# Keys and cached keys in a turned layout, and the top-k searches over five fewer projection units

**Profile.** The page is one execution under the profiler, slowest core; times in us unless marked ns, Lnnn a source line. Parts: engine busy times, 40 slices in busy tenths (PEclk is TensorE's granted clock), DMA queues, the critical chain, the costliest instruction groups (busy, mean ns, idle before and its releaser), DMA issues.

```text
span 789.8 us, 13435 instructions
## 1 busy us (share of the span) xinstructions
PE 725.2 (92%) x5291; PEld 640.8 (81%) x5291; DVE 563.0 (71%) x1048; ACT 394.7 (50%) x653; POOL 49.2 (6%) x39
## 2 busy tenths in 40 slices
PE   6999999999999899989999999999789999999940
PEld 6989999999999899977778989987677777777620
DVE  4144967788884999777753466474887998898647
ACT  4347762467525432255556532310327888888611
POOL 0000000000000000000000000000010111010465
PEclk8999999999999999999999999999979999999965
DMA  8332121121223324144020693660649999999883
GB/s 243 109 115 64 55 97 55 55 88 52 85 85 110 107 95 127 54 159 167 16 70 31 224 368 96 154 234 27 249 156 304 373 374 369 393 365 391 230 175 120
DMA packets 95233, 131.06 MB, mean 166 GB/s; under 512 B 10721, under 2 KB 77281, under 8 KB 95169
## 3 DMA queue, kind: packets, MB, share of 16 engines
q1 hardware_dynamic: 87712, 106.98, 40.5%
q0 software_dynamic: 3360, 12.06, 6.0%
q10 hardware_dynamic: 4096, 11.14, 3.6%
HBM read 111.13 MB, written 18.89 MB: 165 GB/s over the span
## 4 chain that ended last, share of the span: by engine, by line
PE 68%; DVE 14%; ACT 6%; DMA 5%; issue 4%; POOL 1%; SPq 1%; ACTq 0%; DVEq 0%; POOLq 0%
PE pp L868 27%; PE pw L1219 11%; PE pp L1066 5%; PE pp L1242 5%; PE pp L848 3%; PE pw L926 2%; ACT w_hi L1325 2%; DVE w_lo L1792 2%; PE pw L1035 2%; PE pw L1015 2%; PE pp L999 2%; PE pp L1205 1%; DMA Gt<-ye_d,deste 1%; DMA xtok<-in_x_sample_dram 1%; PE pp L824 1%
## 5 line engine op out<-in xcount | busy, mean ns | idle before, releaser
L868 PE MATMUL pp<-x_hi,w_hi 128*128 128x288 f32 (+1 forms) x608 | 187.6, 309 | 4.6 <-DVE w_lo L1792 3.2
L868 PE MATMUL pp<-x_lo,w_hi 128*128 128x288 f32 (+1 forms) x608 | 179.2, 295 | 0.0
L868 PE MATMUL pp<-x_hi,w_lo 128*128 128x288 f32 (+1 forms) x608 | 179.1, 295 | 0.0
L868 PEld LDWEIGHTS pp<-x_hi,w_hi 128*128 128x128 f32 (+1 forms) x608 | 114.6, 189 | 12.6 <-issue 9.6
L868 PEld LDWEIGHTS pp<-x_lo,w_hi 128*128 128x128 f32 (+1 forms) x608 | 113.6, 187 | 0.2
L868 PEld LDWEIGHTS pp<-x_hi,w_lo 128*128 128x128 f32 (+1 forms) x608 | 113.4, 186 | 0.0
L1792 DVE TENSOR_TENSOR w_lo<-w_raw,w_hi 128x2048 fp32r<-128x2048 f32 (+1 forms) x30 | 67.1, 2235 | 33.3 <-ACT w_hi L1325 33.1
L2285 DVE TENSOR_TENSOR glo<-wgu,ghi 128x1024 fp32r<-128x1024 f32 x64 | 76.7, 1219 | 1.7 <-ACT ghi L1602 1.5
L1602 ACT ACTIVATE ghi<-wgu 128x1024 fp32r<-128x1024 f32 x64 | 65.6, 1055 | 0.0
L1726 POOL DMA_INDIRECT xg<-x_d,stok x16 | 17.8, 1110 | 694.4 <-DVE stok L2335 578.3
L1325 ACT ACTIVATE w_hi<-w_raw 128x2048 fp32r<-128x2048 f32 (+1 forms) x30 | 56.0, 1865 | 5.0 <-ACT gring L1361 4.1
(11 more groups left out here) (359 smaller groups left out, 1620.9 us busy)
## 6 DMA issues: line engine op xcount, KB each, us to landing
w_raw<-in_w_in_dram SPq DMA_DIRECT2D x23, 1024.0 KB, 5.3
wgu<-in_w_gate_dram SPq DMA_DIRECT2D x16, 1024.0 KB, 12.5
wgu<-in_w_up_dram SPq DMA_DIRECT2D x16, 1024.0 KB, 14.7
wd<-in_w_down_dram SPq DMA_DIRECT2D x16, 1024.0 KB, 13.5
ye_d<-ysb ACTq DMA_DIRECT2D x14, 448.0 KB, 6.6
gates_d<-gring ACTq DMA_DIRECT2D x16, 288.0 KB, 2.1
w_raw<-in_w_out_dram SPq DMA_DIRECT2D x4, 1024.0 KB, 6.5
gates_early<-gates_d SPq DMA_DIRECT2D x4, 576.0 KB, 4.0
```

The costliest lines, as they stand in the source:

```text
L868: mm = pe.matmul(pp[0:wide, b, 0:HT], lw, rx, start=(k == 0 and y == 0), stop=(k == last and y == 2))
```

**Old kernel.**

- median of 3 runs: 792.02 us (791.45 to 792.83)
- the profiled execution's own span: 789.8 us
- TensorE busy, of the span: 725.2 us (92%)
- VectorE busy: 563.0 us (71%)
- ScalarE busy: 394.7 us (50%)
- chain that ended last: PE 68%, DVE 14%, ACT 6%, DMA 5%
- granted TensorE clock, 225 to 345 us: 1.00
- turning of the cached index keys on TensorE: at 39.41 us, 0.22 us of the chain
- turning of cached keys (2 times) and new keys (5 times): from 278.18 to 298.75 us, 0.44 us of the chain each
- closing of tile 1's choice on VectorE, with its last pick: 261.16 to 266.09 us
- closing of tile 2's choice on VectorE: 292.68 to 297.04 us
- VectorE idle for ScalarE's norms: 245.65 to 256.48 us
- TensorE idle for the low part of the first query group: 2.01 us, to 276.36 us

**Computes.**

```python
hq, hf, hi, hg, aq, ak, av, iq, ik, iw, g_hg, g_att = split_in(x @ w_in)
k_a = ak.reshape(B, T, ATT_HEADS, ATT_DIM)               # an output: new_k
k_all  = concatenate([past_k, k_a], axis=1)              # sample only
ki_all = concatenate([past_ki, ik], axis=1)
s_idx = einsum('bthd,bsd->bths', qi, ki_all) * IDX_SCALE
score = where(admissible, einsum('bth,bths->bts', wi * IDX_W_SCALE, relu(s_idx)), -inf)
top_val, top_idx = top_k(score, topk)                    # 128 keys; 80 for the sample
logits = einsum('bthd,btjhd->bthj', q, k_all[top_idx]) * ATT_SCALE
o_att = softmax(logits) @ v_all[top_idx]
```

**Patch.** The host lays the cached keys and cached index keys with the depth on the rows, so that they are loaded straight into `kcT` and `kicT`; the new keys are stored from `ka` as they lie, in one transfer, and the host turns them. The turnings on TensorE, their copies on ScalarE and the five "kt" units are gone. The list is five units shorter between unit 49 and the attention, so 31 places are there for 32 picks: `pick_at` now holds lists, unit 49 has two picks, and pick n (from 1 on) stands at unit 48 + n. Before, the picks 0 to 7 stood at units 49 to 56, 8 and 9 at 58 and 59, 10 to 15 at 60 to 65.

```diff
@@ -54,7 +54,7 @@
 SCORED = (3, 4, 2, 1)
-CHUNKS = {"kt": 1, "br": 4}
+CHUNKS = {"br": 4}
 
@@ -112,9 +112,6 @@
         group("in", C_AQ + GW * j, GW, halves("aq", 2 * j, 2 * j + 1))
-    after = [n + 1 for n, u in enumerate(units) if u[1] == "aq"]
-    for i in range(NT):
-        units.insert(after[i + 1] + i, (None, "kt", 0, i))
     for j in range(2):
@@ -143,8 +140,6 @@
     put(step(UNITS + 2), ("norms", 0))
-    for j in range(2):
-        put(8 * unit_of["aq", 0, 0] + 8 * j + 4, ("cache", j))
     for a in range(NA + AHEAD + 2):
...
@@ -277,7 +272,6 @@
         ki2 = ia("ki2", [P, T])
-        kic = ia("kic", [P, 2, 2, ID])
         kicT = ia("kicT", [P, PAST])
@@ -291,9 +285,7 @@
         vc = aa("vc", [P, 2, 512])
-        kc = Area(aa.at)("kc", [P, 2, 512])
         Lm = aa("Lm", [P, RING, 512])
-        ktok = aa("ktok", [P, 2, 512])
         PT = aa("PT", [P, PTS, 4, P])
...
@@ -633,8 +623,7 @@
 
-            for dup in range(2):
-                sp.dma_start(kic[:, :, dup, :], cache_idx_k[0, 0].rearrange("(j p) d -> p j d", p=P)).then_inc(s_kic, 16)
+            sp.dma_start(kicT[:], c_idx).then_inc(s_kic, 16)
             sp.dma_start(reset[:], c_reset).then_inc(s_const, 16)
...
@@ -661,13 +650,13 @@
                     sp.wait_ge(s_y, 1)
-                    sp.dma_start(kc[:], cache_k[0, 0].rearrange("(j p) h d -> p j (h d)", p=P)).then_inc(s_kc, 16)
+                    sp.dma_start(kcT[:], c_keys).then_inc(s_kc, 16)
                     sp.dma_start(vc[:], cache_v[0, 0].rearrange("(j p) h d -> p j (h d)", p=P)).then_inc(s_kc, 16)
                 if g == units[unit_of["av", 0, 0]][0]:
-                    for i in range(NT):
-                        emptied(sp, unit_of["kt", 0, i])
-                        dst = nk_p[0, 0, i * P:(i + 1) * P] if i < 4 else nk_s[0, 0]
-                        sp.dma_start(dst.rearrange("s h d -> s (h d)"), ktok[0:ROWS[i], i % 2, :]).then_inc(s_kst[i % 2], 16)
+                    for c in range(4):
+                        for half in range(2):
+                            emptied(sp, unit_of["ak", c, half])
+                    sp.dma_start(nk, ka[:]).then_inc(s_kst, 16)
                 if g == units[AT0][0] + 2:
...
@@ -834,15 +822,7 @@
                         pe.wait_ge(s_wl, g + 1)
-                if kind == "kt":
-                    r = ROWS[part]
-                    if part == 0:
-                        for half in range(2):
-                            for c_ in range(4):
-                                emptied(pe, unit_of["ak", c_, half])
-                    for c_ in range(4):
-                        mm = pe.transpose(pp[0:r, b, c_ * P:(c_ + 1) * P], ka[:, c_, part * P:part * P + r], ident[:])
-                elif kind in ("hi", "av"):
+                if kind in ("hi", "av"):
                     r = ROWS[part]
@@ -871,10 +851,6 @@
 
-                pe.wait_ge(s_kic, 32)
-                for j in range(2):
-                    mm = pe.transpose(pw[:, 2, j * P:(j + 1) * P], kic[:, j].rearrange("p a b -> p (a b)"), ident[:])
-                mm.then_inc(s_it, 1)
                 for half in range(2):
@@ -889,8 +865,8 @@
                 if s == 0:
-                    pe.wait_ge(s_itc, 2)
-                    pe.wait_ge(s_kic, 48)
+                    pe.wait_ge(s_itc, 1)
+                    pe.wait_ge(s_kic, 32)
                     for c in range(2):
@@ -974,21 +950,16 @@
 
-            def cache_keys(j):
-                pe.wait_ge(s_kc, 32)
-                for c in range(4):
-                    mm = pe.transpose(pw[:, j, c * P:(c + 1) * P], kc[:, j, c * P:(c + 1) * P], ident[:])
-                mm.then_inc(s_ct, 1)
-
             def logits(a):
...
                 if a == 0:
-                    pe.wait_ge(s_ctc, 2)
+                    pe.wait_ge(s_kc, 32)
                     pe.wait_ge(s_msc, 2 * HH)
...
                         for half in range(2):
+                            emptied(pe, unit_of["ak", c, half])
                             emptied(pe, unit_of["aq", c, half])
...
@@ -1351,10 +1322,6 @@
                     dst = gring[:, c % 2, at:end]
-                elif kind == "kt":
-                    if part >= 2:
-                        act.wait_ge(s_kst[part % 2], 16 * (part // 2))
-                    src, dst = pp[0:ROWS[part], b, :], ktok[0:ROWS[part], part % 2, :]
                 elif kind in ("hi", "av"):
@@ -1371,8 +1338,6 @@
                 act.wait_ge(s_it, 1)
-                act.activation(kicT[:], pw[:, 2, 0:PAST], ACT.Copy).then_inc(s_itc, 1)
-                act.wait_ge(s_it, 2)
                 act.activation(tok4[:, 0:4, :], pw[:, 3, 0:272].rearrange("p (i c) -> p i c", c=68), ACT.Copy).then_inc(a_chain, 1)
@@ -1474,10 +1439,6 @@
 
-            def cached_keys(j):
-                act.wait_ge(s_ct, j + 1)
-                act.activation(kcT[:, :, j * P:(j + 1) * P], pw[:, j, :].rearrange("p (c t) -> p c t", c=4), ACT.Copy).then_inc(s_ctc, 1)
-
             def hg_high():
...
@@ -1971,7 +1932,7 @@
                 if a == 0:
-                    dve.wait_ge(s_ctc, 2)
+                    dve.wait_ge(s_kc, 32)
                     link(dve.memset(mask0[:], 0.0))
@@ -2011,8 +1972,10 @@
             first_pick = unit_of["hq", 2, 0] + 21
-            pick_at = {first_pick + n * (AT0 - 2 - first_pick) // len(picks): p for n, p in enumerate(picks)}
-            assert len(pick_at) == len(picks) and max(pick_at) < AT0 - 1
+            pick_at = {}
+            for n, p in enumerate(picks):
+                pick_at.setdefault(first_pick + n * (AT0 - 2 - first_pick) // len(picks), []).append(p)
+            assert max(pick_at) < AT0 - 1
             for n in range(BR0):
@@ -2043,9 +2006,8 @@
                     times_queries(1, range(LEVELS))
-                if n in pick_at:
-                    i, first, last = pick_at[n]
-                    if n == first_pick:
+                for i, first, last in pick_at.get(n, []):
+                    if (i, first) == picks[0][0:2]:
                         dve.wait_ge(s_kd, HH)
@@ -2469,12 +2431,30 @@
 
-_INS = ("x_prompt", "x_sample", "cache_k", "cache_v", "cache_idx_k", "state_hgrn", "w_in", "hg_norm_w",
+def laid_keys(inputs):
+
+
+    import numpy as np
+    keys = inputs["cache_k"][0, 0].reshape(PAST, 4, P).transpose(2, 1, 0)
+    idx = inputs["cache_idx_k"][0, 0].T
+    return {"c_keys": keys, "c_idx": np.concatenate([idx, idx], axis=0)}
+
+
+_INS = ("x_prompt", "x_sample", "c_keys", "cache_v", "c_idx", "state_hgrn", "w_in", "hg_norm_w",
         "w_br_hg", "w_br_att", "w_out", "ln1_g", "ln1_b", "ln2_g", "ln2_b", "w_rg", "b_rg", "w_re", "b_re",
...
 _OUTS = ((1, TP, D), (1, TS, D),
-         (1, 1, TP, AH, AD), (1, 1, TP, AH, AD), (1, 1, TP, ID), (1, 1, HH, P, P),
-         (1, 1, TS, AH, AD), (1, 1, TS, AH, AD), (1, 1, TS, ID), (1, 1, HH, P, P))
+         (P, 4, T), (1, 1, TP, AH, AD), (1, 1, TP, ID), (1, 1, HH, P, P),
+         (1, 1, TS, AH, AD), (1, 1, TS, ID), (1, 1, HH, P, P))
+
+
+def turned(outs):
+
+
+    import numpy as np
+    y_p, y_s, nk, nv_p, nik_p, ns_p, nv_s, nik_s, ns_s = outs
+    keys = np.ascontiguousarray(nk.transpose(2, 1, 0)).reshape(1, 1, T, AH, AD)
+    return y_p, y_s, keys[:, :, 0:TP], nv_p, nik_p, ns_p, keys[:, :, TP:], nv_s, nik_s, ns_s
 
...
```

More of the change, by code:

```diff
@@ L170, with encoder_layer @@
 LEVEL_PARTS = [(0, 1), (2, 3, 4), (5, 6)]
-def encoder_layer(nc, x_prompt, x_sample, cache_k, cache_v, cache_idx_k, state_hgrn, w_in, hg_norm_w,
+def encoder_layer(nc, x_prompt, x_sample, c_keys, cache_v, c_idx, state_hgrn, w_in, hg_norm_w,
                   w_br_hg, w_br_att, w_out, ln1_g, ln1_b, ln2_g, ln2_b, w_rg, b_rg, w_re, b_re,
                   w_gate, w_up, w_down, c_ident, c_pairs, c_reset, c_lower, c_small, c_eoff, c_tid, c_order, c_iota, c_tidf,
-                  y_prompt, y_sample, nk_p, nv_p, nik_p, ns_p, nk_s, nv_s, nik_s, ns_s):
+                  y_prompt, y_sample, nk, nv_p, nik_p, ns_p, nv_s, nik_s, ns_s):
     groups, units = plan()
@@ L505, in encoder_layer @@
         s_store = sem("s_store")
-        s_kst = [sem("s_kst0"), sem("s_kst1")]
+        s_kst = sem("s_kst")
         s_kc = sem("s_kc")
         s_sk = sem("s_sk")
-        s_ct = sem("s_ct")
-        s_ctc = sem("s_ctc")
         s_lg = sem("s_lg")
@@ L653, in _ @@
                     sp.dma_start(ki2[64:128, :], kiw[0:64, :]).then_inc(s_kic, 16)
-                    sp.wait_ge(s_itc, 2)
+                    sp.wait_ge(s_itc, 1)
                     sp.dma_start(nik_p[0, 0].rearrange("(i p) c -> p i c", p=P), tok4[:, 0:4, 0:64]).then_inc(s_store, 16)
@@ L686, in _ @@
                 sp.wait_ge(s_gst[c], 16 * 8)
-                sp.wait_ge(s_kst[c], 16 * (3 - c))
+            sp.wait_ge(s_kst, 16)
             sp.wait_ge(s_O, NA)
@@ L791, in _ @@
             sp.wait_ge(s_sk, 32)
-            for c in range(2):
-                sp.wait_ge(s_kst[c], 16 * (3 - c))
+            sp.wait_ge(s_kst, 16)
         @block.tensor
@@ L1150, in _ @@
```

(10 more changed lines are left out.)

**Forecast.** From 200 to 331 us TensorE was taken as the bound, VectorE's order nearly a second; 0.2 and 3.1 us removed against 1.5 and 3.0 waited gave about 1 us slower, 793.0 us, range 790.6 to 794.8.

**Effect.** Run time stayed within half a per cent, up by 0.37%.

| | before | changed |
|---|---|---|
| median of 9 runs | 792.92 us (791.45 to 794.88) | 796.59 us (792.82 to 798.98) |
| span of the profiled execution | 789.8 us | 795.3 us |
| TensorE busy | 725.2 us | 722.0 us |
| VectorE busy | 563.0 us | 563.0 us |
| ScalarE busy | 394.7 us | 390.8 us |

The ratio is 1.0037, with a 95% interval of 1.002 to 1.0053: slower by 2.9 us (1.6 to 4.2). TensorE has 3.2 us less to do and the kernel takes longer.

A forecast was written before the change was run, and what follows sets the result against it.

The forecast's parts named there:

- The turnings lie on the path and are worth 3.3 us: TensorE's chain: seven turnings at 0.44 us and the index keys' 0.22 us leave it, 3.3 us removed.
- The nineteenth recurrence step waits 1.5 us for its sums: Three picks instead of two stand before it: sums end at 231.7 us, TensorE comes at 230.2, 1.5 us of waiting.
- The first query group is untouched: Ahead of it two picks of tile 2 (5.0 us) replace tile 1's last and its closing (4.9 us): nothing changes.
- The second query group waits near 3 us: Tile 2's closing (4.4 us) precedes its low part, ending near 292.1 us; TensorE would come at 289.3.
- What the wait costs: At the second query group: near 3 us of waiting, giving back the turnings' 3.1 us; no further cost was named.
- "The transfers lie off it": ScalarE's copies and the transfers were said to lie off TensorE's chain; no time was counted for them.
- The sum: 0.2 and 3.1 us removed, 1.5 and 3.0 or a little less waited for: about 1 us slower, 793.0 us.
- "Later low parts have 3 us of slack and more": Low parts after the second query group's were said to have 3 us of slack and more, so no wait there.
- the case that the first wait vanishes and half of the second: Faster side: recurrence wait gone and half the second query group's, 790 us; chance of faster 0.15.

**Why the prediction failed.**

**Main cause of the loss.** The search picks moved forward against the rest of VectorE's work, and TensorE waited for that work. The kernel before, with its turnings and transfers kept and only the picks moved to their new places, took 796.38 us where it had 793.52 (ratio 1.0041, 1.0028 to 1.0054), as much as the whole change (796.59 against 792.92 us, ratio 1.0037, 1.002 to 1.0053). With the picks placed so that neither a sum nor a query group's low part comes late behind them, the kernel took 790.34 us in the new layout and 790.14 us in the old, 0.5% less than the 794.22 us of the kernel before beside them, and 0.9% less than with the picks spread evenly in the same layout.

Two totals don't show this cause. With the picks of the changed kernel put back exactly where they had stood it took 796.44 us, ratio 1.0028 (1.0013 to 1.0043). Its trace reaches the value units 4.0 us sooner than the changed kernel's, counted from the first long group (280.44 against 284.44). Behind them two loads took 0.8 us more together, and TensorE's clock fell from 340 to 344 us and from 510 to 515 us, where the changed kernel's trace has 1.00. With only the closing of that search and its last two picks put behind the low part, the changed kernel took 796.04 us (1.0035): the wait of 3.0 us was gone, but the clock fell at the first query group. So the cause is shown up to the value units; what comes behind them differs from one execution to the next by as much as the loss.

**The turnings lie on the path and are worth 3.3 us: right.** Between those two roomily placed kernels the time from the first long matmul group to the value units was 276.10 against 279.42 us.

**The nineteenth recurrence step waits 1.5 us for its sums, since three picks and not two stand before it: right.** TensorE waited 1.3 us, and the norms' product, counted from the first long group, began 1.4 us later than before.

**The first query group is untouched: right.** Its wait was 2.1 us after 2.0.

**The second query group waits near 3 us, since a search's closing stands before its low part: right,** 2.96 us.

**What the wait costs: wrong, the term was mis-sized.** The prediction took the wait at its length. TensorE's clock fell behind it: granted 0.65 on average from 294 to 298 us, where the records have no other levels than 1.2 and 2.4 GHz (0.50 and 1.00), and the group's 96 matmuls took 14.23 us and not 12.75. That is 1.5 us more. With TensorE kept busy on useless matmuls in that wait, the group behind took 12.72 us. The Trainium skill's page "TensorE: Matmul & The Clock Gate", in "What's actually happening", also has two levels, half and full, chosen by how busy the engine has been; the trace agrees on the two levels. With this term the value units come 2.85 us later by that count, where the prediction had about 1.2: 1.4 us up to the norms, 0.1 at the first query group, 3.0 and 1.5 at the second, less 3.1 of turnings.

**"The transfers lie off it": wrong, a term was missed.** It holds for the keys' own transfers. But TensorE's program became 60 instructions shorter (5261 matmuls and as many weight loads, where it had 5291 of each), and its instructions are fetched in packets by the same DMA engines as the data. The fetches came later against the work, and two fell into loads that the chain runs through. In the kernel before one packet came from 439.0 us, ahead of the late gates' load at 441.04; in the changed kernel it came from 449.0 us, inside the load that began at 443.93. The late gates' load took 8.21 us after 7.25, the last output weights' 6.72 after 5.54, 2.1 us together. With 60 instructions of idle waits given to TensorE, and the layout left as changed, they took 7.29 and 5.46 us. The total didn't show this gain (ratio 1.0035 after 1.0037), as the waits delayed the start of the work by 1.7 us. The Trainium skill's page "Runtime: NRT & Kernel Launch", in "Terms", has the instruction memory refilled in 16 KiB blocks; the trace agrees, with 43 packets for 0.70 MB on that queue.

**The sum.** About 1 us was forecast; 1.5 us for the clock and 2.1 us for the fetches make 4.6 us. The profiled executions differ by 5.5 us (0.3 us of it at the start), the ratio says 2.9 (1.6 to 4.2). That of the kernel before is among its fastest and has no fall of the clock from 25 to 570 us, though it too waits 2.0 us for the first query group. Whether the clock falls at a wait or in the attention behind the value units differs from one trace to the next, so that 1.5 us is not a constant of the kernel; how much of it the kernel before pays on average stays open. A part of the miss lies in the base: the prediction added to 792.02 us, the median of three runs, and nine runs have 792.92.

**"Later low parts have 3 us of slack and more": right for the changed kernel, and yet the deeper point was missed.** There the first value group's low part ended at 302.35 us and TensorE came at 308.26. In the kernel before, the slack was 1.1 us: the low part ended at 304.02 and TensorE came at 305.12. From the norms to the value units VectorE has no pause in the kernel before. With the picks put back exactly where they had stood and the turnings gone, the first value group waited 2.1 us for its low part: taking 3.3 us from TensorE could bring only 1.15 us to the value units without a new order on VectorE. The prediction had 790 us for the case that the first wait vanishes and half of the second. The old order, in which both are gone, didn't give that (796.44 us); the order with room for every search did (790.34 us).

**What to carry to other kernels.**

When work leaves the busiest engine, read the next engine's timeline for the slack it had: here 1.1 us at one group decided what 3.3 us of saved work could bring. When an even spread of filler work is cut anew, list what each piece now stands in front of; a wait that it makes costs its length and, when the clock fell behind it here, 1.5 to 1.8 us more. And where a load on the chain is longer without more bytes, look for a packet of instructions in its stretch: shortening TensorE's program by 60 instructions moved two of its fetches by 7 and 3 us against the loads.

**What the runs showed of the hardware.**

A wait of 2.0 to 2.1 us for the first query group's low part stood in seven traces. The clock fell behind it in three (the changed kernel with tile 2's closing moved back, with the filled wait, and with idle waits added), and not in the kernel before, in it with the new order, in the changed kernel, or in the changed kernel with the picks where they had been. The time that a fall at a query group cost its 96 matmuls was 1.5 to 1.8 us.

In the attention, between 334 and 344 us, the clock fell in six of the ten traces. From the value units to the late gates' load these six took 137.2 to 137.6 us, the other four (the kernel before, the changed kernel, with the filled wait, with idle waits) 135.7 to 136.2 us.

A packet of 16 KB of TensorE's instructions held one DMA engine for about 1.2 us (14.6% of 16 engines for half a microsecond) in one load, and for 0.9 to 1.9 us in the others (11.6% to 23.4%). Loads of 1 and 2.3 MB with such a packet in them were 0.8 to 2.1 us longer than in the kernel before; the four of 1 MB ran on at their end at about one sixteenth of the rate. The excess doesn't follow the packet's own time (2.1 us of excess with a packet of 1.1 us, 1.2 with one of 1.9), and what makes it up stays open.

Waits that are already met are not free on TensorE: 60 instructions of them moved the first long group by 1.0 to 1.7 us. A matmul of 128 by 128 fp32 on the identity, with start and stop, showed as two instructions and 0.22 us; a turning of the same size as one and 0.11 us.
